# A two-layer hybrid trunk on one core: 25 constant products in the waits of the recurrence's first tile, and 24 more ahead of its last up-projection parts

## The chip, the cores and the metric

The kernel runs as one program on one core of a Trainium2 chip. The metric is the device time of one execution in microseconds (us); lower is better. The core has five engines that run side by side and wait for each other by semaphores: PE (TensorE, matrix products), DVE (VectorE), ACT (ScalarE), POOL (GpSimd) and SP, which issues the transfers. Products land in eight banks of PSUM, called `acc[0..3]` and `pb[0..3]` here.

## What is computed

The reference is one step of a backbone of two layers over 384 tokens (128 context, 256 latent) of width 1024. Cut to what the change touches, a layer is:

```python
x = layer_norm(ALPHA * x + 0.5 * m(2) * swiglu(adaln(x, 0)))
out_a, out_b = gqa(...), differential_attention(...)
S = S * w_t + (S @ -kk_t) (x) (kk_t * a_t) + v_t (x) k_t      # RWKV-7, both directions, 8 heads of 64
up = einsum('btim,imd->btid', [out_a, out_b, out_c], w_up)    # three branches of 512 to 1024
out = sum(sigmoid(gates) * up) @ w_out
x = layer_norm(ALPHA * x + m(5) * out); x = layer_norm(ALPHA * x + 0.5 * m(8) * swiglu(adaln(x, 2)))
```

Here `(x)` is an outer product per head. Everything is float32.

## The kernel before

Activations lie with their channels on the 128 partitions and the 384 tokens in the free dimension. A product with weights is taken as three products of split operands (`mm3`, lines 903 to 907: high by high, low by high, high by low); ACT writes the high part of a weight chunk (line 1733), DVE its low part (line 2328). In the profile such a product reads `L905`, `L906`, `L907`, with 128x384 results. A product of plain float32 operands shows as two records each (a row of `x6` stands for three products).

Per layer the order is: first feed-forward, the input projection, attention with projections as filler, then the recurrence (RWKV-7) and, behind it, the output projection `("w", m)` and the second feed-forward. All orders are written out by hand, one instruction stream per engine.

The recurrence is done in chunks. The 512 channels make four tiles `j = 0..3` of two heads each (`NB` is 4). For a tile PE forms in this order: `gram(j, 0..3)` (products of queries, keys and bonuses, read by ACT and DVE, which mask them), `turn_tok` (transposes of keys by products with a 64x64 identity), `turn_start` (transposes that start the inverse of a triangular matrix), and then six doubling levels (`level_lx0_u1`, `level_u0_lx1`, `level_ut`) that build the inverse. Every product of 64x64 or 64x128 goes through `quads`, so that all of them carry line 1309. In tiles 1 to 3 the scan of the tile before (`scan_right`, `scan_solve`, `scan_update`) is interleaved between these steps on PE. In tile 0 there is no earlier scan, so the same steps stand there alone:

```python
gram(j, 0) ... prepare_decay(j + 1, 0); prepare_decay(j + 1, 1); gram(j, 1)
turn_tok(j, 0, 0); gram(j, 2); turn_start(j, 0); turn_tok(j, 0, 1)
gram(j, 3); turn_tok(j, 1, 0); turn_start(j, 1); level_lx0_u1(j, 1) ...
```

On DVE the reads of the gram products are lines 2730 and 2732 (`gr`), the starting matrices lines 2741 and 2747 to 2750 (`xt`, `xi`), the levels lines 2756 and 2766. ACT takes the triangles `lt` (line 1981), the transposed keys (`copy_tok`, line 1986, semaphore `tok_ready`) and the level products `tl` (line 1991).

Behind the last tile comes the recurrent branch's up-projection. `early_up(m, k)` (line 1105) multiplies tile `k` of the branch for output rows `m`; 18 such parts for `k` 0 to 2 are spread over the last scan by `EARLY_STEPS = (2, 1, 0, 1, 0, 0, 1, 1, 1, 2, 9)`, the last nine of them behind `tile_root`. Then follow the parts for `k = 3`, which wait for the branch's last low part (`brc_ready`, made by POOL at line 2272), and `up(2, 3)`:

```python
early_ups(EARLY_STEPS[2 * NSTEP + 2])
for m in range(EARLY):
    early_up(m, NB - 1)
up(2, KD // 2 - 1, brc_hi, brc_lo)
```

DVE reads the finished rows in turn (line 2624, `guc`), adds them to `merged` (line 2631) and splits the sum, with three `w_lo` splits (line 2328) in between; the output projection on PE (`project_first`, rows with `out_lo`) starts when the last of these splits is done.

Of the kernel before, what the change touches and what calls it, by code (L numbers as in the profile page):

```python
# [29 lines left out]
TOK = TP + TS  # L30
# [226 lines left out]
def build(nc, I, O):  # L257
# [29 lines left out]
    def since(l, s, n):  # L287

        return l * per_layer[s.name] + n
# [7 lines left out]
    with glob:  # L297
# [52 lines left out]
        ident = cst[:, CO_ID:CO_ID + 128]  # L350
# [92 lines left out]
        pb = [glob.enter_context(nc.psum_tensor(f"pb{i}", [128, 512], F32)) for i in range(4)]  # L443
# [77 lines left out]
        def early_bank(m):  # L521
            return pb[(m + 2) % 4]
# [7 lines left out]
        def tok_bank(j, k):  # L530
            return gbank(("u", 1, KD - ACC + k)) if j == 0 else acc[3]
# [183 lines left out]
        with nc.Block() as block:  # L715
# [149 lines left out]
            def _(pe):  # L865
# [21 lines left out]
                for l in range(DEPTH):  # L887
# [99 lines left out]
                    def token_sums(col, of, first):  # L987
# [3 lines left out]
                                           start=first and c == 0, stop=True, skip_group_check=True)  # L991
                        return mm

                    def spread(bank, of):

                        for c in range(NCH):
                            mm = pe.matmul(bank[:, c * 128:(c + 1) * 128], of[:, c:c + 1].to_broadcast([128, 128]), ident,  # L997
                                           start=True, stop=True)
                        return mm
# [393 lines left out]
                    def turn_start(j, d):  # L1393

                        pe.wait_ge(gram_read, since(l, gram_read, 4 * j + 2 + 2 * d))
                        pe.wait_ge(xt0_ready, since(l, xt0_ready, 2 * j + d + 1))
                        for q in range(NQ):
                            mm = quads(pb[d][:, q * CH:(q + 1) * CH], xts[j % 2][:, NQ * d + q, :], id64, True, True)
                            if d == 1:
                                mm = quads(pb[3][:, q * CH:(q + 1) * CH], id64, xts[j % 2][:, NQ + q, :], True, True, True)  # L1400
                        mm.then_inc(xi_t, 1)
# [94 lines left out]
                    def scan_right(j, i):  # L1496

                        chains = scan_chains(i)
                        pe.wait_ge(sp_ready, since(l, sp_ready, 5 * j + (1, 3, 4, 5)[i]))
                        if i == 0:  # L1500
                            pe.wait_ge(tok_ready, since(l, tok_ready, 4 * (j + 1)))
                            for c in chains:
                                state_new(j, c)
                        for s, d, q in chains_held(i):
                            if i == 1:
                                state_new(j, (s, d, q))
                            mm = quads(slot(acc[0], s), ar[:, j % 2, d, q, 0, :], states(j, i)[:, s, :], False, True)
                        mm.then_inc(r_done, 1)
                        if i == 2:
                            pe.wait_ge(spo_ready, since(l, spo_ready, j + 1))  # L1510
                            for c in chains:
                                state_new(j, c)

                    def scan_solve(j, i):

                        if i == 0 and j >= 1:
                            pe.wait_ge(gn_moved, since(l, gn_moved, 2 * j))
                        pe.wait_ge(r_ready, since(l, r_ready, NSTEP * j + i + 1))
                        if i == 0:
                            pe.wait_ge(xt_ready, since(l, xt_ready, 2 * (NL + 1) * (j + 1)))  # L1520
                        for s, d, q in scan_chains(i):
                            out_new(j, i, (s, d, q))
                            mm = quads(slot(acc[0], 4 + s), xts[j % 2][:, NQ * d + q, :], rs[:, s, :], True, True)
                        mm.then_inc(sa_done, 1)
                        if i < 2:
                            old_state(j, i, chains_held(i))
# [84 lines left out]
                    for j in range(NB):  # L1611
# [5 lines left out]
                        if old:  # L1617
                            scan_right(s, 0)
                            scan_solve(s, 0)
                        if nxt:  # L1620
                            prepare_decay(j + 1, 0)
                            prepare_decay(j + 1, 1)
# [4 lines left out]
                        gram(j, 2)  # L1627
                        if old:
                            scan_right(s, 1)
                        turn_start(j, 0)  # L1630
                        if old:
                            scan_solve(s, 1)
                        turn_tok(j, 0, 1)
                        if old:
                            scan_update(s, 1)
                        gram(j, 3)
                        if old:
                            scan_right(s, 2)
                        turn_tok(j, 1, 0)
                        if old:  # L1640
                            scan_solve(s, 2)
                        turn_start(j, 1)
                        if old:
                            scan_update(s, 2)
# [38 lines left out]
                    def early_ups(n):  # L1683
                        for _ in range(n):
                            early_up(*next(pieces))
# [13 lines left out]
                    tile_gate(NB - 1)  # L1699
                    tile_root(NB - 1)  # L1700
                    early_ups(EARLY_STEPS[2 * NSTEP + 2])
                    for m in range(EARLY):
                        early_up(m, NB - 1)
                    up(2, KD // 2 - 1, brc_hi, brc_lo)
# [1297 lines left out]
```

## Time and profile before

| | us |
|---|---|
| median of three runs | 2526.67 |
| lowest, highest | 2526.55, 2532.33 |
| span of the profiled execution | 2519.7 |
| PE busy within the span | 2379.6 (94%) |
| mean granted clock of PE | 0.973 of full speed |

The span runs from the first to the last instruction. The page gives no time of its own for the profiled execution beside the span; the median of the runs is 7.0 us longer than it. One execution holds the recurrence twice, once per layer: its first tile starts at about 718 us and at about 1957 us, its last up-projection parts at 921.8 and 2163.3 us. The granted clock is given as a share of 2.4 GHz; 0.50 is 1.2 GHz.

### The profile page before, as it was taken

What the parts mean: (1) busy time and instruction counts of PE and PEld (TensorE: products, weight loads), DVE (VectorE), ACT (ScalarE), POOL (GpSimd) and SP (SyncE); (2) the same over time, 40 slices, a digit from 0 to 9 for tenths busy, and PEclk for the clock granted to TensorE, in tenths of its full rate; (3) what the DMA queues carried; (4) which work ended last, traced back from release to release, by engine and by line L of the source; (5) the groups of instructions that cost most, each with busy time, mean ns of one, the idle gap of its engine ahead of it and who ended that gap; (6) DMA issues with size and microseconds to landing.
All of it is one profiled execution on the core that took longest, in us unless ns stands there. A gap on an engine that the chain in (4) does not pass through costs nothing.

```text
span 2519.7 us, 56070 instructions
## 1 busy us (share of the span) xinstructions
PE 2379.6 (94%) x23632; PEld 2228.4 (88%) x23632; DVE 1368.0 (54%) x2301; ACT 1031.8 (41%) x1677; POOL 342.1 (14%) x330
## 2 busy tenths in 40 slices
PE   6999999999988889999999999999999788899998
PEld 5899989889977779999988999998899777899998
DVE  3434456477488756344443334655765876554444
ACT  3333244355644435333343333444556343353332
POOL 0000032000033304000120001320000433130002
PEclk8999999999989999999999999999999899999999
DMA  8875634332300023554457765343333000344442
GB/s 286 265 229 177 216 98 134 92 95 85 105 15 4 29 56 114 172 176 125 150 179 237 221 186 182 99 114 91 95 85 92 3 4 29 89 117 128 127 120 86
DMA packets 468550, 309.32 MB, mean 123 GB/s; under 512 B 15330, under 2 KB 427468, under 8 KB 468172
## 3 DMA queue, kind: packets, MB, share of 16 engines
q1 hardware_dynamic: 468032, 305.65, 40.4%
q8 instruction: 187, 3.06, 0.5%
q14 instruction: 63, 0.52, 0.1%
q10 hardware_dynamic: 268, 0.09, 0.0%
HBM read 302.30 MB, written 3.41 MB: 121 GB/s over the span
## 4 chain that ended last, share of the span: by engine, by line
PE 84%; DVE 9%; issue 2%; ACT 2%; DMA 1%; POOL 1%; SPq 1%; DVEq 0%; ACTq 0%; POOLq 0%
PE acc L905 22%; PE acc L906 21%; PE acc L907 21%; PE pb L1309 4%; PE acc L1309 2%; PE pb L982 2%; PE pb L990 1%; DMA raw<-in_ffn_w_in 1%; PE pb L1236 1%; PE pb L997 1%; DVE w_lo L2328 1%; DVE merged L2631 1%; PE pb L905 1%; DVE gr L2732 1%; PE acc L969 0%
## 5 line engine op out<-in xcount | busy, mean ns | idle before, releaser
L905 PE MATMUL acc<-xm_hi,w_hi 128*128 128x384 f32 x2288 | 784.5, 343 | 28.7 <-DVE xm_lo L2338 24.4
L2328 DVE TENSOR_TENSOR w_lo<-raw,w_hi 128x1024 fp32r<-128x1024 f32 (+2 forms) x432 | 533.9, 1236 | 509.5 <-ACT w_hi L1733 501.0
L907 PE MATMUL acc<-xm_hi,w_lo 128*128 128x384 f32 x2288 | 771.3, 337 | 0.0
L906 PE MATMUL acc<-xm_lo,w_hi 128*128 128x384 f32 x2256 | 760.6, 337 | 0.0
L1733 ACT ACTIVATE w_hi<-raw 128x1024 fp32r<-128x1024 f32 (+2 forms) x432 | 446.2, 1033 | 316.1 <-PE acc L907 224.0
L905 PEld LDWEIGHTS acc<-xm_hi,w_hi 128*128 128x128 f32 x2288 | 434.7, 190 | 59.8 <-issue 49.0
L907 PEld LDWEIGHTS acc<-xm_hi,w_lo 128*128 128x128 f32 x2288 | 434.3, 190 | 0.0
L906 PEld LDWEIGHTS acc<-xm_lo,w_hi 128*128 128x128 f32 x2256 | 428.9, 190 | 0.5
L905 PE MATMUL acc<-h_hi,w_hi 128*128 128x384 f32 x704 | 238.9, 339 | 0.0
L907 PE MATMUL acc<-h_hi,w_lo 128*128 128x384 f32 x704 | 237.1, 337 | 0.0
L906 PE MATMUL acc<-h_lo,w_hi 128*128 128x384 f32 x704 | 237.1, 337 | 0.0
L1768 ACT ACTIVATE sa<-acc 128x384 f32<-128x384 f32 x88 | 43.3, 492 | 428.9 <-PE acc L907 428.7
L2192 POOL TENSOR_TENSOR ln_sum<-x 128x384 f32<-128x384 f32 x12 | 17.6, 1470 | 879.4 <-DVE x L2354 879.2
L905 PEld LDWEIGHTS acc<-h_hi,w_hi 128*128 128x128 f32 x704 | 132.4, 188 | 5.0 <-issue 5.0
L906 PEld LDWEIGHTS acc<-h_lo,w_hi 128*128 128x128 f32 x704 | 132.4, 188 | 0.0
L907 PEld LDWEIGHTS acc<-h_hi,w_lo 128*128 128x128 f32 x704 | 132.4, 188 | 0.0
L2440 DVE TENSOR_TENSOR hf<-sa,acc 128x384 f32<-128x384 f32 x88 | 48.8, 555 | 145.9 <-PE acc L907 138.3
L2246 POOL TENSOR_TENSOR ltm<-lt,cst 128x384 f32<-128x384 f32 x80 | 83.7, 1047 | 145.1 <-PE pb L1309 86.4
L2354 DVE SCALAR_TENSOR_TENSOR x<-acc,modv,x 128x128 f32<-128x128 f32 x88 | 32.7, 413 | 108.3 <-PE acc L907 108.1
L1309 PE MATMUL pb<-xi,ltm 64*64 64x64 f32 x1920 | 79.2, 229 | 11.0 <-POOL ltm L2246 4.7
L1309 PE MATMUL pb<-xt,tl 64*64 64x64 f32 x1920 | 79.8, 223 | 5.9 <-issue 5.8
L1991 ACT ACTIVATE tl<-pb 128x384 f32<-128x384 f32 x80 | 39.2, 491 | 111.8 <-PE pb L1309 111.5
(394 smaller groups left out, 3472.9 us busy)
## 6 DMA issues: line engine op xcount, KB each, us to landing
raw<-in_ffn_w_in SPq DMA_DIRECT2D x176, 512.0 KB, 4.1
modw<-in_w_mod SPq DMA_DIRECT2D x69, 1024.0 KB, 6.4
raw<-in_w_in SPq DMA_DIRECT2D x114, 512.0 KB, 4.1
raw<-in_ffn_w_out SPq DMA_DIRECT2D x64, 512.0 KB, 3.8
raw<-in_w_up SPq DMA_DIRECT2D x24, 512.0 KB, 3.6
raw<-in_ffn_w_out SPq DMA_DIRECT2D x26, 384.0 KB, 3.2
raw<-in_w_out SPq DMA_DIRECT2D x16, 512.0 KB, 4.0
modx<-in_w_mod SPq DMA_DIRECT2D x3, 1024.0 KB, 9.3
```

Of the source, the lines that this page charges most:

```text
L905: pe.matmul(out, lhs[0], rhs[0], start=first, stop=False)
L906: pe.matmul(out, lhs[0], rhs[1], start=False, stop=False)
L907: return pe.matmul(out, lhs[1], rhs[0], start=False, stop=last)
L982: mm = pe.matmul(pb[2 if late else 1][32 * k:32 * k + 32, :], cond_at(Q - (LATE_Q if late else PRE_Q), 4 * r + k), slot[:, k, :], start=r ...
L1309: mm = pe.matmul(out[HALVES[1 - i] if cross else hp], lhs[hp], rhs[hp], start=start, stop=stop, skip_group_check=True)
L1733: done(act.activation(w_hi[:, c % SPL, 0:w], raw[:, c % RAW, 0:w], ACT.Copy), hi_done)
L1768: freed(l, act.activation(sa[:, j % 2, :], gbank(ka)[:, 0:TOK], ACT.Silu), ka)
L1991: done(act.activation(tl[:, NQ * d:NQ * d + NQ, :].rearrange("p q s -> p (q s)"), lx_bank(n, d)[:, 0:TOK], ACT.Copy), tl_ready)
L2246: done(pool.tensor_tensor(ltm[:, u, :], lt[:, u, :], over(cst[:, o:o + CH], NQ), ALU.mult), ltm_ready)
L2328: done(dve.tensor_tensor(w_lo[:, c % SPL, 0:w], raw[:, c % RAW, 0:w], w_hi[:, c % SPL, 0:w].bitcast(F32), ALU.subtract), lo_done)
L2354: ins = dve.scalar_tensor_tensor(out=x[:, m, a:b], in0=gbank(key)[:, a:b], scalar=modv[:, 3 * s + 2, m, gi:gi + 1], in1=x[:, m, a:b], op0= ...
L2440: freed(l, dve.tensor_tensor(hf[:, j % 2, :], sa[:, j % 2, :], gbank(kb)[:, 0:TOK], ALU.mult), kb)
```

## The change

PE gets products of the constant identity with itself that nobody reads. A function `constants(bank, n)` writes `n` of them, 128x128 in float32, into the first 128 columns of a bank. In tile 0 alone, 6 stand behind `gram(0, 0)` (into `pb[0]`), 11 ahead of `turn_start(0, 0)`, 5 ahead of `gram(0, 3)` and 3 ahead of `turn_start(0, 1)` (all three into the bank that the first transposed keys have left). The 11 stand behind a wait of their own for ACT's copy of that bank. 24 more stand ahead of the first `early_up(m, 3)`; they go into columns 384 to 511 of a bank of which the up-projection uses columns 0 to 383.

```diff
+                    def constants(bank, n):
+                        for _ in range(n):
+                            pe.matmul(bank[:, 0:128], ident, ident, start=True, stop=True)
 ...
                         if old:
                             scan_right(s, 0)
                             scan_solve(s, 0)
+                        if j == 0:
+                            constants(pb[0], 6)
                         if nxt:
                             prepare_decay(j + 1, 0)
 ...
                         gram(j, 2)
                         if old:
                             scan_right(s, 1)
+                        if j == 0:
+                            pe.wait_ge(tok_ready, since(l, tok_ready, 1))
+                            constants(tok_bank(0, 0), 11)
                         turn_start(j, 0)
 ...
                             scan_update(s, 1)
+                        if j == 0:
+                            constants(tok_bank(0, 0), 5)
                         gram(j, 3)
 ...
                             scan_solve(s, 2)
+                        if j == 0:
+                            constants(tok_bank(0, 0), 3)
                         turn_start(j, 1)
 ...
                     early_ups(EARLY_STEPS[2 * NSTEP + 2])
+                    for _ in range(24):
+                        pe.matmul(early_bank(0)[:, TOK:TOK + 128], ident, ident, start=False, stop=False, skip_group_check=True)
                     for m in range(EARLY):
                         early_up(m, NB - 1)
```

On PE, in the first tile, from the first transposed keys to the second `turn_start`, the order before is this (`pb<-ar,kt` ends a `gram`, `acc<-cst,bt` and `acc<-cst,kt` are `turn_tok`, `pb<-cst,xt` starts a `turn_start`):

```order
L1309 MATMUL acc<-cst,bt 64x64 x12
L1309 MATMUL pb<-ar,bt 64x128 x2
...
L1309 MATMUL pb<-ar,kt 64x128 x2
L1309 MATMUL pb<-cst,xt 64x64 x12
L1309 MATMUL acc<-cst,kt 64x64 x12
L1309 MATMUL pb<-ar,bt 64x128 x2
...
L1309 MATMUL acc<-cst,bt 64x64 x12
L1309 MATMUL pb<-cst,xt 64x64 x2
```

The same place with the change (line 997 is now `constants`, and line 1314 is what line 1309 was):

```order
L1314 MATMUL acc<-cst,bt 64x64 x12
L1314 MATMUL pb<-ar,bt 64x128 x2
...
L1314 MATMUL pb<-ar,kt 64x128 x2
L997 MATMUL acc<-cst 128x128 x11
L1314 MATMUL pb<-cst,xt 64x64 x12
L1314 MATMUL acc<-cst,kt 64x64 x12
L997 MATMUL acc<-cst 128x128 x5
...
L1314 MATMUL acc<-cst,bt 64x64 x12
L997 MATMUL acc<-cst 128x128 x3
L1314 MATMUL pb<-cst,xt 64x64 x2
```

Nothing has changed places; 11, 5 and 3 products stand between the steps that were there.

On PE behind the last tile, the end of the nine early parts and the first part of tile 3 read before:

```order
L906 MATMUL acc<-xm_hi,w_hi 128x384
L907 MATMUL acc<-xm_hi,w_lo 128x384
L905 MATMUL pb<-xm_hi,w_hi 128x384
L906 MATMUL pb<-xm_hi,w_hi 128x384
L907 MATMUL pb<-xm_hi,w_lo 128x384
```

and with the change:

```order
L906 MATMUL acc<-xm_hi,w_hi 128x384
L907 MATMUL acc<-xm_hi,w_lo 128x384
L1717 MATMUL pb<-cst 128x128 x24
L905 MATMUL pb<-xm_hi,w_hi 128x384
L906 MATMUL pb<-xm_hi,w_hi 128x384
L907 MATMUL pb<-xm_hi,w_lo 128x384
```

The 24 stand behind the last early part and ahead of all six parts of tile 3. The orders of the other engines are as they were.

## Rows read from the trace of the kernel before

**Rows 1.** The page's granted TensorE clock in 40 slices of the span.
```profile
PEclk8999999999989999999999999999999899999999
```

**Rows 2.** Stretches, both first tiles: us; PE, PEld, DVE, ACT, POOL busy; clock; DMA; GB/s.
```profile
726.00:728.00 2.00, 0.71 (x14) 0.74 (x16) 1.90 (x4) 0.00 (x0) 0.00 (x0) 0.70 0.00 0
...
740.00:742.00 2.00, 2.00 (x47) 1.39 (x45) 1.38 (x4) 1.63 (x4) 1.00 (x1) 0.88 0.03 8
...
1978.00:1980.00 2.00, 2.00 (x69) 1.93 (x65) 0.56 (x1) 1.13 (x3) 1.39 (x2) 0.62 0.00 0
```

**Rows 3.** Waits of PE, 716 to 750 us: us in total, times, longest.
```profile
PE pb L1309 <- DVE xt L2741: 3.9, 2, 2.9
PE pb L1342 <- DVE gr L2732: 1.8, 1, 1.8
PE pb L1309 <- DVE xi L2747: 1.5, 1, 1.5
```

**Rows 4.** The chain that ended last, layer 0's first tiles: start us, us, what.
```profile
731.22 1.59 PE pb L1309 x24
...
733.33 0.37 DVE gr L2730
...
735.02 2.50 PE pb L1309 x66
...
741.83 1.54 PE pb L1309 x72
...
769.10 0.70 PE pb L1309 x24
```

**Rows 5.** DVE in order of time, ahead of the second `turn_start`: start, us, operation.
```profile
731.70 0.96 DVE L2681 TENSOR_TENSOR_SCAN cs<-cst,sg 128x384 f32<-128x384 f32 x1
```

**Rows 6.** ACT in order of time, the first copy of transposed keys.
```profile
723.85 0.49 ACT L1986 ACTIVATE btok<-acc 128x384 f32<-128x384 f32 x1 [0.24 <-PE acc L1309]
```

**Rows 7.** The chain, three float32 products of 128x128 at the full clock.
```profile
958.79 0.67 PE acc L997 x6
```

**Rows 8.** PE in order of time, six such products at half the clock.
```profile
976.34 2.93 PE L997 MATMUL pb<-cst,ln_st 128*128 128x128 f32 x12 [0.33 <-DVE ln_st L2409]
```

**Rows 9.** Stretches in which DVE's busy time is read: first tile, its end, last parts.
```profile
733.33:743.08 9.75, 8.78 (x254) 8.01 (x252) 7.23 (x15) 4.15 (x8) 3.90 (x4) 0.63 0.01 4
...
749.58:762.32 12.74, 9.06 (x384) 8.40 (x384) 12.07 (x20) 4.45 (x10) 7.79 (x8) 1.00 0.02 4
...
923.13:935.05 11.92, 6.15 (x36) 5.83 (x34) 11.46 (x19) 5.27 (x8) 0.00 (x0) 0.86 0.31 89
```

**Rows 10.** PE in order of time: layer 0's last parts and output projection; layer 1's places.
```profile
921.63 0.34 PE L907 MATMUL acc<-xm_hi,w_lo 128*128 128x384 f32 x1
921.81 0.33 PE L905 MATMUL pb<-xm_hi,w_hi 128*128 128x384 f32 x1
...
935.25 0.66 PE L905 MATMUL pb<-xm_lo,w_hi 128*128 128x384 f32 x1 [5.98 <-DVE w_lo L2328]
...
1966.42 1.23 PE L1309 MATMUL pb<-cst,xt 64*64 64x64 f32 x18 [2.89 <-DVE xt L2741]
...
2163.25 0.33 PE L905 MATMUL pb<-xm_hi,w_hi 128*128 128x384 f32 x1
```

**Rows 11.** POOL in order of time, the branch's last low part.
```profile
920.55 1.02 POOL L2272 TENSOR_TENSOR xm_hi<-osum,xm_hi 128x384 fp32r<-128x384 f32 x1 [17.99 <-ACT xm_hi L2027]
```

**Rows 12.** DVE in order of time, its first read of the last parts.
```profile
923.13 0.55 DVE L2624 SCALAR_TENSOR_TENSOR guc<-gate,pb 128x384 f32<-128x384 f32 x1 [0.29 <-PE pb L907]
```

**Rows 13.** One place of the last tile in layers 0 and 1: the clock of 2 us.
```profile
860.00:862.00 2.00, 2.00 (x71) 2.00 (x65) 1.23 (x3) 0.38 (x1) 0.00 (x0) 0.50 0.00 0
...
2100.00:2102.00 2.00, 2.00 (x110) 2.00 (x102) 1.43 (x4) 0.38 (x1) 0.00 (x0) 1.00 0.03 8
```

**Rows 14.** DVE at that place in layers 0 and 1, with its wait for PE.
```profile
862.95 0.42 DVE L2787 COPY sas<-acc 128x256 f32<-128x256 f32 x1 [1.65 <-PE acc L1309]
...
2101.81 0.42 DVE L2787 COPY sas<-acc 128x256 f32<-128x256 f32 x1 [0.51 <-PE acc L1309]
```

## The prediction

> **What bounds the kernel now.** I read the page first: its line of granted clocks shows four slices below full speed besides the first, two of them where the recurrence's first tiles lie and two at its end [rows 1]. Then I cut those places into stretches of 2 us. In layer 0 the clock falls to half (1.2 GHz) inside 726 to 728 us, while PE is busy 0.71 of 2 us, and is back inside 740 to 742; in layer 1 it is back inside 1978 to 1980 [rows 2]. A stretch at mixed levels tells how much of it was slow: 0.88 of full speed over 2 us is 0.48 us at half, so the slow time ends at 740.48; 0.62 gives 1.52 us, so 1979.52.
>
> The waits of PE there show why it idles: in the first tile it waits for DVE four times, 1.8 us for the masks `gr`, 2.9 and 1.0 (together 3.9) for `xt`, and 1.5 for `xi` [rows 3]. The reader is to see that these are no waits that products could shorten. Up to 731 us the chain runs on DVE. From there it crosses to PE [rows 4], and only from there on does PE's clock cost time.
>
> At the end of the recurrence I looked for the wait that the 24 products would stand in, and PE's timeline does not have it: the last part of tile 2 starts at 921.63, the first part of tile 3 at 921.81 [rows 10], which is the 0.18 us that such products take in a row anyhow. POOL has the operand ready at 920.55 + 1.02 = 921.57 [rows 11]. PE's real idle time, 5.98 us, lies behind these parts, ahead of the output projection [rows 10].
>
> **A product's price.** Three float32 products of 128x128 take 0.67 us on the chain at full clock [rows 7], 0.223 us each; at half clock six take 2.93 us, 0.49 each [rows 8].
>
> **The 25 products of the first tile.** At full clock they take 6 x 0.223 = 1.34 us in the wait of 1.8, 11 x 0.223 = 2.45 in the wait of 2.9, 5 x 0.223 = 1.12 in the 1.5, 3 x 0.223 = 0.67 in the 1.0 [rows 3]. Their cover is DVE's chain, and I cost all at nothing. The tightest are the 11: they also wait for ACT's copy, done at 723.85 + 0.49 = 724.34 [rows 6], so they end near 726.8; `turn_start` waits behind them on PE, but only till 727.29 (in layer 1 it starts at 1966.42 behind the same 2.89 us [rows 10]). If that cover went, or the clock were at half before, 5 and 3 would need 2.45 and 1.47 us, about 1.0 and 0.5 more than their waits.
>
> What they can give back is half of the time that PE spends at half clock on the chain. Two pieces:
>
> - `gram(0, 3)`: 24 products, 1.59 us from start to end at half clock; 24 of the same form at full clock are a piece of 0.70 us [rows 4]. DVE's next read came at 733.33 [rows 4], but DVE itself is busy with a scan until 731.70 + 0.96 = 732.66 [rows 5]. So the saving is 733.33 - 732.68 = 0.65 us, not 0.89.
> - From 735.02 to 741.83, PE is on the chain without a break [rows 4], slow until 740.48: 5.46 us, at full clock 2.73. From that comes what the other engines then hold up. DVE was busy 7.23 us in the 9.75 us from 733.33 to 743.08 [rows 9]; with about 0.03 us between its 15 instructions it has 2.1 us to give there. Its `xi` at 743.08 had some 0.4 us of slack to the PE step behind it. I take 2.4 us.
>
> Together 3.0 us. The upper bound is 0.65 + 2.73 = 3.4, the lower one with DVE's slack alone 0.65 + 2.1 = 2.7; below that lies only the case that the clock falls anyhow (a rival). Layer 1 has the same waits and is slow as long: again 3.0. What comes next is DVE, busy 12.07 of 12.74 us from 749.58 on [rows 9], and it moves as a whole, so nothing of the gain should be lost there.
>
> **The 24 products.** Behind them on PE stand all parts of tile 3. With no wait to fill, the first part starts 24 x 0.223 = 5.35 us later, at about 927.2. DVE waits for it: its first read at 923.13 stood 0.29 us for PE [rows 12], and from there to 935.05, where the output projection is freed, DVE is busy 11.46 of 11.92 us [rows 9]. A chain that full starts later and ends later by the same amount. ACT's and DVE's next weight splits stand behind these reads in their programs and move along. Does the clock give some of it back? The 5.98 us idle behind the parts stays as long, since both its ends move, so the clock should fall there as before. I cost the edit at 5.3 us per layer. Bounds: below, if a product cost one of its two records, 24 x 0.11 = 2.7; above 5.4, since the clock in 923 to 929 is full. At half clock it would be 24 x 0.49 = 11.8, which I leave out because PE is busy without a break ahead of it.
>
> The price is the one place where a page speaks differently. The Trainium skill, "TensorE: Matmul & The Clock Gate", section "Back-to-back issue gap", gives about 81 ns for a 128-column product with its weight load; by that figure 24 would cost an estimated 1.9 us and the sum would come to 2 x (1.9 - 3.0) = -2.2 us. The chain shows 0.223 us for this kind, plain float32 [rows 7], and the measurement decides.
>
> **The sum.** Per layer -3.0 + 5.3 = +2.3 us, over both +4.6. The profiled span of 2519.7 becomes 2524.3; the median stood 7.0 us above that span, so 2526.67 + 4.6 gives 2531.3 us, 0.18% more. A measurement of this kernel tells 0.3% (7.6 us) from no change; this is inside it.
>
> **Rivals.**
>
> - *The clock falls all the same (slower).* Place: between the 5 products and `turn_start(0, 1)`. At full clock the two steps ahead of the 5 take half of what they took, so about 1.5 us of the wait for `xi` stays open behind the 5, and 1.2 us behind the 3. If the clock falls in one of these, PE starts 735's work slow, and the 2.4 us are gone in that layer; if already ahead of `gram(0, 3)`, all 3.0. For it: the same wait in the same step of the last tile kept the clock in layer 1 and lost it in layer 0 (1.00 and 0.50 in the 2 us behind it [rows 13]), so where a wait falls in time decides, and the products do not rule it out. Against: these gaps are shorter than the 2.9 us at which it fell here. It decides from a lost gain of about 1.5 us per layer on. Both layers: 10.6 - 1.3 = +9.3, up to +10.6, so 2536.0 to 2537.3; one layer: +7.0, 2533.7. Chance 0.22.
> - *The 24 are cheap, or stand in a wait after all.* At one record each, 2.7 us, the sum is 2 x (2.7 - 3.0) = -0.6, 2526.1; if they cost nothing it is -6.0, 2520.7. For it only the products' two overlapping records; against it the piece of 0.67 us for three and the missing wait [rows 7, 10, 11]. Chance 0.09, of which nothing-at-all 0.03; even that stays inside 7.6 us unless flips of the next kind help.
> - *Later falls of the clock move.* The fall in the last tile of layer 0 made DVE wait 1.65 us where it waited 0.51 in layer 1 [rows 14], so each fall that comes or goes is worth about 1.1 us. All of the recurrence moves earlier by 3 us, so two or three of them can flip: +-2 us around any case. Chance that this decides the sign of the difference: 0.12, between 2525 and 2528.
>
> **How the numbers follow.** The forecast (gain in both layers, 24 at full price) has 0.57. Its own spread is +-2.5 us, 2528.8 to 2533.8. Reaching to both other ends, the range is 2525.0 (cheap products or favourable flips) to 2537.5 (gain lost in both layers); what is left out beyond is below 0.15. Slower by over 0.3% (above 2534.3) takes half of the first rival and the upper edge of the forecast: 0.22. Faster by over 0.3% (below 2519.1) needs free products and luck: 0.04. The rest, 0.74, is within.
>
> **What would show it.** Right: granted clock 1.00 from 718 to 745 us and in the same place of layer 1; PE's `gram(0, 3)` still starting near 731.2, `turn_start(0, 1)` near 734.4 instead of 735.0, and the step that started at 741.83 starting near 738.8. Then PE busy with 24 products for 5.3 us ahead of `early_up(0, 3)`, DVE's first `guc` waiting some 5 us for PE, the idle time ahead of the output projection still about 6 us. It would be wrong if the clock column shows 0.50 again in 728 to 742, if `prepare_decay`, `turn_start` or `gram(0, 3)` start late behind the products, or if the stretch from the last tile-2 part to the output projection (13.6 us) does not grow by 5 us.

## The result, and the profile after

The changed kernel takes 2532.74 us (median of 22 runs, 2526.28 to 2536.47) against 2527.96 us for the kernel before, run beside it (22 runs, 2519.24 to 2535.40). The ratio is 1.0018 [1.0011, 1.0025]: slower by 2.8 to 6.3 us. The forecast was 2531.3 us, 4.6 us slower and inside the 0.3% (7.6 us) named in the prediction; that is what came. With 22 runs of each kernel the loss itself is clear of noise.

The two profiled executions differ by more, 2519.7 and 2529.1 us of span. One execution of each says little about 5 us: the profile before came from one of the quicker runs of its kernel (a second profile of the same kernel, below, spans 2523.8). So the totals are taken from the medians, and the traces only show where time lies.

The page's line of granted clocks has no digit below 9 behind the first; in [rows 1] the slices that hold the two first tiles have one (63 us each, the 12th and the 32nd):

```profile
PEclk8999999999999999999999999999999999999999
```

**The first tile.** Stretches of 2 us in layer 0; the columns are those of [rows 2], the last three being clock, DMA share and GB/s.

```profile
724.00:726.00 2.00, 1.82 (x22) 1.66 (x22) 1.86 (x5) 0.00 (x0) 0.00 (x0) 1.00 0.00 0
726.00:728.00 2.00, 2.00 (x55) 1.93 (x51) 1.86 (x5) 0.49 (x1) 0.00 (x0) 1.00 0.00 0
728.00:730.00 2.00, 0.82 (x15) 0.66 (x18) 1.90 (x4) 0.00 (x0) 0.00 (x0) 1.00 0.00 0
...
740.00:742.00 2.00, 1.79 (x89) 1.68 (x93) 1.24 (x3) 1.32 (x4) 0.98 (x1) 1.00 0.03 8
```

The clock is 1.00 throughout, also in 728 to 730, where PE is busy only 0.82 of 2 us. The waits of PE in 714 to 748 us, against [rows 3]:

```profile
PE pb L1314 <- DVE xi L2763: 1.2, 1, 1.2
PE pb L1314 <- issue: 1.1, 1, 1.1
PE pb L1314 <- DVE xt L2757: 0.9, 2, 0.7
...
PE pb L1347 <- DVE gr L2748: 0.2, 1, 0.2
```

The waits of 1.8 and 2.9 us for `gr` and `xt` have shrunk to 0.2 us each; the ones behind the 5 and the 3 products are 1.2 and 0.7 us. One wait is new: 1.1 us that no engine ends ("issue"; what ends it is read below). PE in order of time shows the products in their places (L997; two records each):

```profile
717.69 1.60 PE L997 MATMUL pb<-cst 128*128 128x128 f32 x12
...
722.88 2.72 PE L997 MATMUL acc<-cst 128*128 128x128 f32 x22
725.78 0.74 PE L1314 MATMUL pb<-cst,xt 64*64 64x64 f32 x18 [0.18 <-DVE xt L2757]
...
727.16 1.38 PE L997 MATMUL acc<-cst 128*128 128x128 f32 x10
729.72 0.33 PE L1314 MATMUL pb<-ar,bt 64*64 64x128 f32 x2 [1.18 <-DVE xi L2763]
...
731.22 0.94 PE L997 MATMUL acc<-cst 128*128 128x128 f32 x6
732.88 0.27 PE L1314 MATMUL pb<-cst,xt 64*64 64x64 f32 x2 [0.72 <-DVE xt L2757]
```

Each stands inside its wait: what follows is still released by DVE. In this execution layer 0 began its first `gram` at 716.88 us, 1.51 us earlier than in the profile before, so times from here on are compared after taking 1.51 off.

**The last up-projection parts.** PE in order of time, layer 0, then the same place in layer 1, against [rows 10]:

```profile
920.78 0.34 PE L907 MATMUL acc<-xm_hi,w_lo 128*128 128x384 f32 x1
920.96 5.52 PE L1717 MATMUL pb<-cst 128*128 128x128 f32 x48
926.24 0.42 PE L905 MATMUL pb<-xm_hi,w_hi 128*128 128x384 f32 x1
...
939.77 0.66 PE L905 MATMUL pb<-xm_lo,w_hi 128*128 128x384 f32 x1 [5.98 <-DVE w_lo L2344]
...
2164.96 5.52 PE L1717 MATMUL pb<-cst 128*128 128x128 f32 x48
2170.23 0.42 PE L905 MATMUL pb<-xm_hi,w_hi 128*128 128x384 f32 x1
```

The 24 products start 0.18 us behind the part ahead of them, with no wait, and the first part of tile 3 starts 926.24 - 920.78 = 5.46 us behind the last of tile 2, where it was 0.18. DVE's first read now waits 5.63 us for PE, against 0.29 in [rows 12]:

```profile
927.64 0.55 DVE L2640 SCALAR_TENSOR_TENSOR guc<-gate,pb 128x384 f32<-128x384 f32 x1 [5.63 <-PE pb L907]
```

The idle time ahead of the output projection is still 5.98 us, and from the last tile-2 part to that projection it is 18.99 and 18.98 us in the two layers, where it was 13.62 and 13.63.

### The profile page after: what moved, and what is told of

It is laid out like the page before. It is cut to its first block, busy times and chain, and to the rows that moved or that the text cites. A ratio compares the mean times of both kernels' runs of the same rounds, so it can differ in the third digit from the quotient of the medians.

```text
span 2529.1 us, 56462 instructions
## 1 busy us (share of the span) xinstructions
PE 2395.8 (95%) x23828; PEld 2243.2 (89%) x23828; DVE 1369.9 (54%) x2301; ACT 1031.9 (41%) x1677; POOL 339.8 (13%) x330
## 4 chain that ended last, share of the span: by engine, by line
PE 84%; DVE 10%; issue 2%; ACT 2%; DMA 1%; POOL 1%; SPq 0%; DVEq 0%; ACTq 0%; POOLq 0%
PE acc L905 22%; PE acc L906 21%; PE acc L907 21%; PE pb L1314 4%; PE acc L1314 2%; PE pb L982 2%; PE pb L990 1%; DVE w_lo L2344 1%; PE pb L1241 1%; PE pb L1002 1%; DVE merged L2647 1%; PE pb L905 1%; DMA modx<-in_w_mod 1%; DVE gr L2748 1%; PE pb L1261 0%
```

## Experiments

Eleven kernels, each timed against the kernel before. They change only products whose results nobody reads; the computation is whole in all of them. "24 only", "the moved 24 only" and "11 only" are the kernel before with products added; the others are edits of the change. Of these, the kernels named after the first tile, "wide in both places" and "6 and 11 only" lack the 24 ahead of the last parts; below, only the first cut of code shows that edit. The theories that the expectations name:

- **A**, the prediction: the first tile gives 3.0 us per layer, the 24 cost 5.3 us per layer.
- **B**: the first tile gives nothing, and the 24 cost about half.
- **C**: the stretch up to the output projection is paced by DVE, whatever PE's clock behind it.
- **S**: at full clock PE outruns the delivery of its instructions, so added instructions cost by their count.
- **P**: what is given back behind the first tile is the pace of DVE and POOL, or of PE at full clock, whatever was added.
- **G**: without the 5 and the 3, the clock falls in the waits behind them (the prediction's first rival). **H**: the 11 alone keep it.

| kernel | median, us | before beside it, us | ratio |
|---|---|---|---|
| change | 2532.74 | 2527.96 | 1.0018 [1.0011, 1.0025] |
| first tile only | 2523.10 | 2527.18 | 0.9983 [0.9974, 0.9992] |
| 24 only | 2533.03 | 2527.18 | 1.0027 [1.0018, 1.0037] |
| 48 in place of 24 | 2543.14 | 2527.18 | 1.0064 [1.0052, 1.0077] |
| 24 moved behind `up(2, 3)` | 2517.65 | 2527.18 | 0.9968 [0.9956, 0.9980] |
| the moved 24 only | 2518.00 | 2528.31 | 0.9965 [0.9953, 0.9976] |
| first tile, 8 wide products | 2517.54 | 2528.31 | 0.9965 [0.9954, 0.9977] |
| first tile, narrow products | 2520.60 | 2528.31 | 0.9973 [0.9961, 0.9985] |
| wide in both places | 2511.87 | 2528.31 | 0.9948 [0.9928, 0.9968] |
| first tile, 6 and 11 only | 2520.50 | 2526.13 | 0.9977 [0.9968, 0.9986] |
| first tile, 11 only | 2521.02 | 2526.13 | 0.9983 [0.9974, 0.9992] |
| kernel before, again | 2525.53 | 2526.13 | 1.0003 [0.9991, 1.0016] |

### The two halves of the change

The change without the 24, and the 24 without the rest:

```diff
-                    for _ in range(24):
-                        pe.matmul(early_bank(0)[:, TOK:TOK + 128], ident, ident, start=False, stop=False, skip_group_check=True)
```

> The 25 products of the first tile alone, without the 24. Theory A (the first tile gives 3.0 us per layer through the clock, the 24 cost 5.3 us per layer on the chain): 6.0 us under the kernel before, ratio 0.9976. Rival B (the first tile gives nothing that lasts, since the trace of the changed kernel shows the gain of layer 0 gone by the end of its recurrence, and the 24 cost half of their duration): no difference, 1.0000. Both expect the granted clock at 1.00 throughout the first tile.

Measured: 2523.10 us, 0.9983 [0.9974, 0.9992], a gain of 4.3 us [2.0, 6.6]. That is 2.15 us per layer; A's 3.0 lies inside the interval, B's nothing outside it.

```diff
                     early_ups(EARLY_STEPS[2 * NSTEP + 2])
+                    for _ in range(24):
+                        pe.matmul(early_bank(0)[:, TOK:TOK + 128], ident, ident, start=False, stop=False, skip_group_check=True)
                     for m in range(EARLY):
```

> The 24 products ahead of the last up-projection parts alone, the first tile as before. Theory A: 10.6 us over the kernel before, ratio 1.0042, the first part of tile 3 starting 5.3 us after the last part of tile 2 in each layer, and still about 6.0 us idle ahead of the output projection. Rival B (they cost half of their duration): about 5 us, 1.0020.

Measured: 2533.03 us, 1.0027 [1.0018, 1.0037], a loss of 6.9 us [4.5, 9.4]. In its trace the first part of tile 3 starts 5.45 and 5.46 us behind the last of tile 2, as after the change. Two layers at 5.28 would be 10.6; the interval ends a little short of that, and it holds B's 1.0020 as well. So this run by itself doesn't decide between A's price and B's; the next one does. The two halves have opposite signs.

### Twice the 24, and the same 24 in the real wait

```diff
-                    for _ in range(24):
+                    for _ in range(48):
                         pe.matmul(early_bank(0)[:, TOK:TOK + 128], ident, ident, start=False, stop=False, skip_group_check=True)
```

> The changed kernel with 48 products in place of 24 ahead of the last up-projection parts. Theory A: another 10.6 us over the changed kernel, 15.2 us over the kernel before, ratio 1.0060. Rival B: another 5 us, about 1.0040.

Measured: 2543.14 us, 1.0064 [1.0052, 1.0077]. PE in order of time:

```profile
922.10 10.88 PE L1717 MATMUL pb<-cst 128*128 128x128 f32 x96
932.74 0.42 PE L905 MATMUL pb<-xm_hi,w_hi 128*128 128x384 f32 x1
...
946.27 0.66 PE L905 MATMUL pb<-xm_lo,w_hi 128*128 128x384 f32 x1 [5.98 <-DVE w_lo L2344]
```

From the products' start to the first part it is 10.64 us for 48 and 5.28 for 24: 0.22 us each, and not one of them is hidden. Against the first tile alone, 48 cost 2543.14 - 2523.10 = 20.0 us in two layers, 10.0 per layer. B's 1.0040 lies below the interval; with that, B falls in both its halves. The idle time behind keeps its 5.98 us, however late it starts. That is the prediction's chain argument, twice as far.

Then the same 24, behind the last part instead of ahead of the first:

```diff
-                    for _ in range(24):
-                        pe.matmul(early_bank(0)[:, TOK:TOK + 128], ident, ident, start=False, stop=False, skip_group_check=True)
 ...
                     up(2, KD // 2 - 1, brc_hi, brc_lo)
+                    open_group(("w", 0))
+                    for _ in range(24):
+                        pe.matmul(gbank(("w", 0))[:, 0:128], ident, ident, start=True, stop=True)
```

> The first tile's products as in the change, and the 24 moved behind the last up-projection parts, into PE's idle time of 5.98 us ahead of the output projection. Theory A: they cost nothing there, the clock stays at 1.00, and the output projection's first products, 3.3 us at half clock in the kernel before, take half: 1.6 us less per layer. With the first tile 9.2 us under the kernel before, ratio 0.9964. Rival C (the output projection's start is paced by DVE and the weight splits, not by PE's clock): no gain from the 24, same time as the first tile's products alone.

Measured: 2517.65 us, 0.9968 [0.9956, 0.9980], a gain of 5.1 to 11.1 us with products that lost time where they stood ahead of tile 3's parts. PE in order of time:

```profile
929.73 0.34 PE L907 MATMUL acc<-xm_hi,w_lo 128*128 128x384 f32 x1
929.90 5.52 PE L1721 MATMUL pb<-cst 128*128 128x128 f32 x48
936.03 0.41 PE L905 MATMUL pb<-xm_lo,w_hi 128*128 128x384 f32 x1 [0.61 <-DVE w_lo L2345]
936.28 0.34 PE L906 MATMUL pb<-out_lo,w_hi 128*128 128x384 f32 x1
```

The products fill the wait to 0.61 us, and the next products take 0.34 us a record. After the change, at the same place, the records took 0.52 us and the stretches read:

```profile
936.00:938.00 2.00, 0.00 (x0) 0.00 (x0) 1.90 (x5) 1.66 (x3) 0.00 (x0) 0.59 0.22 67
938.00:940.00 2.00, 0.23 (x1) 0.26 (x2) 1.97 (x3) 0.44 (x1) 0.00 (x0) 0.50 0.00 0
940.00:942.00 2.00, 2.00 (x7) 2.00 (x8) 1.90 (x5) 0.52 (x1) 0.00 (x0) 0.50 0.60 162
```

The clock falls in the idle time and the output projection starts at half. With the products behind, it starts at full:

```profile
936.00:938.00 2.00, 1.97 (x11) 2.00 (x12) 1.93 (x4) 0.53 (x1) 0.00 (x0) 1.00 0.38 114
```

So the clock's gain lies in PE's own products behind the wait, not in the wait. C falls. The moved 24 alone, in the kernel before:

```diff
                     up(2, KD // 2 - 1, brc_hi, brc_lo)
+                    open_group(("w", 0))
+                    for _ in range(24):
+                        pe.matmul(gbank(("w", 0))[:, 0:128], ident, ident, start=True, stop=True)
```

> The kernel before with the 24 products in PE's idle time ahead of the output projection alone. Theory A: the clock stays at 1.00 there and the output projection's first products take half, 1.6 us less per layer, 3.2 us less in all, ratio 0.9987. Rival C: no difference, 1.0000; what the run with both had below the first tile alone would then be its own scatter.

Measured: 2518.00 us, 0.9965 [0.9953, 0.9976]. That is 8.9 us [6.1, 11.9], where A said 3.2. In the three traces with products in this wait (24 or, below, 8 wide ones) the rest of a layer behind it is about 2.2 us shorter in the mean than in the ten others, which scatter by some 3 us; that makes some 4.4 us of the 8.9. Where the rest of this kernel's gain lies its trace doesn't settle.

### What is given back behind the first tile

The traces gave this table (worked out from starts of PE's rows, layers 0 and 1): from the first `turn_start` to the first step on line 1357 of the change (`prepare_rate`, 736.68 us in layer 0), from there to the next step on line 1347 (`prepare_decay`, 761.26 us), and the sum of both, as the mean of the two layers.

| kernel | to `prepare_rate`, us | on to `prepare_decay`, us | sum, mean |
|---|---|---|---|
| before | 13.62, 13.58 | 22.44, 22.68 | 36.16 |
| before, again | 13.68, 11.54 | 22.37, 24.84 | 36.22 |
| 24 only | 11.53, 13.18 | 23.20, 22.36 | 35.13 |
| the moved 24 only | 13.62, 13.30 | 22.44, 22.39 | 35.88 |
| change | 10.90, 10.89 | 24.58, 24.03 | 35.20 |
| 48 in place of 24 | 10.90, 11.48 | 24.45, 23.94 | 35.39 |
| 24 moved behind `up(2, 3)` | 10.89, 10.89 | 24.42, 23.46 | 34.83 |
| first tile only | 10.89, 10.90 | 24.41, 24.71 | 35.46 |
| narrow products | 10.89, 10.90 | 24.68, 24.18 | 35.33 |
| 8 wide products | 11.24, 10.90 | 22.74, 23.90 | 34.39 |
| wide in both places | 11.54, 11.08 | 23.66, 22.54 | 34.41 |
| 6 and 11 only | 12.37, 11.34 | 23.27, 22.68 | 34.83 |
| 11 only | 12.19, 10.38 | 23.16, 22.39 | 34.06 |

The first four rows have no product in the first tile. After the change the first stretch gains 2.7 us, where the prediction's two pieces made 3.0; the second gives 1.4 to 2.1 us of it back. The waits of PE in that second stretch, layer 0, before the change (740 to 764 us):

```profile
PE pb L1309 <- POOL ltm L2246: 1.4, 2, 0.8
PE acc L1309 <- DVE xt L2764: 1.3, 1, 1.3
PE pb L1309 <- DVE xi L2756: 0.9, 3, 0.5
```

and after it (736 to 762 us):

```profile
PE pb L1314 <- issue: 2.0, 3, 1.1
PE pb L1314 <- DVE xi L2772: 1.8, 5, 0.8
PE acc L1314 <- DVE xt L2780: 0.7, 1, 0.7
PE pb L1314 <- POOL ltm L2262: 0.6, 1, 0.6
```

2.0 us of waits that no engine ends ("issue") have appeared. PE stops inside a step: of the 48 records of two interleaved groups of products the trace shows 39 ahead of a pause of 1.07 us and 7 behind it. DVE waits for these products. Its order of time is below, the same read of a level (`xi`) and the same operation on `kt` before and after the change, whose lines are 16 further down:

```profile
747.07 0.55 DVE L2756 TENSOR_TENSOR xi<-xi,pb 128x384 f32<-128x384 f32 x1
...
752.09 0.56 DVE L2699 TENSOR_TENSOR kt<-kt,cmix 128x384 f32<-128x384 f32 x1
```

```profile
744.10 0.56 DVE L2772 TENSOR_TENSOR xi<-xi,pb 128x384 f32<-128x384 f32 x1 [1.39 <-PE pb L1314]
...
749.41 1.25 DVE L2715 TENSOR_TENSOR kt<-kt,cmix 128x384 f32<-128x384 f32 x1
```

Taken from the first `gram`, DVE runs 2.71 us earlier than before up to the instruction ahead of that `xi`, and 1.46 behind it. A second pause (0.40 us) takes another 0.37; `kt`, at 1.25 us in place of 0.56, takes 0.69. In layer 1 two waits for PE behind such pauses (1.74 and 1.61 us) take 1.2 and 1.4, part of which comes back where the trace before has pauses of its own (1.4 us).

What ends the pauses can be read from the transfers. The queue q8 that brings PE its instructions moved 187 packets before and 189 after, 3.06 and 3.10 MB, 16 KB each. In 740 to 752 us it moved three; the line of GB/s, in 40 slices of 0.3 us, shows their starts (741.2, 745.4 and 749.6):

```profile
GB/s 0 0 0 0 55 0 0 0 0 0 0 0 0 0 0 0 0 0 55 0 0 0 0 0 0 0 0 0 0 0 0 0 55 0 0 0 0 0 0 0
q8 instruction: 3, 0.05, 1.4%
```

and PE goes on after its two pauses there at

```profile
743.59 0.27 PE L1314 MATMUL pb<-tl,xt 64*64 64x64 f32 x1 [1.07 <-issue]
...
748.03 0.27 PE L1314 MATMUL pb<-tl,xt 64*64 64x64 f32 x2 [0.40 <-issue]
```

1.35 and 1.47 us after the ends of the first two packets (742.24 and 746.56). This holds throughout: in the two recurrences of all 13 traces PE has 258 such pauses of 0.3 us or more, and every one ends 1.2 to 1.6 us after the end of a q8 packet. Of PE's 507 other waits of that length 50 end there. So these pauses end with the delivery of PE's instructions. From one to the next it is some 126 product records or a multiple of that. An estimate from the chain of before: 72 records take 1.54 us at full clock (the piece of 741.83 [rows 4]) and 2.22 mostly at half (the piece that starts at 738.76), so 126 take about 2.7 and 3.9 us. The packets start 3.2 us apart at the least, 3.9 in the median. So at half clock PE uses its instructions about as fast as they come here, and at full clock faster.

That PE outruns the delivery was theory S. S adds that each added instruction costs, so that fewer, wider products should be better and more, narrower ones worse. First wide ones, 8 in place of 25:

```diff
-                        for _ in range(n):
-                            pe.matmul(bank[:, 0:128], ident, ident, start=True, stop=True)
+                        for w in {6: (384, 384), 11: (384, 384, 384, 256), 5: (320, 320), 3: (384,)}[n]:
+                            pe.matmul(bank[:, 0:w], ident, cst[:, CO_ID:CO_ID + w], start=True, stop=True)
```

> The first tile's products alone (no 24), with the same work in a third of the instructions: 8 wide products in place of 25 (128x384, 128x320 or 128x256 each, 2 x 384, 3 x 384 + 256, 2 x 320, 384 columns in the four places). The runs so far show 2.7 us gained up to the first prepare_rate (13.6 to 10.9 us from turn_start), and 1.6 us lost again from there to the next prepare_decay (22.6 to 24.2 us), in PE's waits that no engine ends. Theory S (PE outruns the delivery of its instructions, and the 100 added per layer bring that forward by about 1.6 us): with 64 fewer, that stretch comes back to about 23.2 us, and the kernel to 6.3 us under the one before, ratio 0.9975. Rival P (the loss is the pace of DVE and POOL, which are next, or of PE at full clock, whatever was added): the stretch stays at 24.2 us and the time at that of the first tile's products alone, 0.9983.

Then narrow ones, four times the instructions (800 added to the program, where the 25 add 200):

```diff
-                        for _ in range(n):
-                            pe.matmul(bank[:, 0:128], ident, ident, start=True, stop=True)
+                        for _ in range(2 * n):
+                            quads(bank[:, 0:CH], id64, id64, True, True)
```

> The first tile's products alone (no 24), with the same work in four times the instructions: each product of 128x128 replaced by four of 64x64, two pairs side by side. 300 more instructions per layer. Theory S: PE's unexplained waits grow; an instruction packet of 16 KB (256 instructions of 64 bytes) comes about every 4 us there, so the recurrence takes up to 4.7 us per layer longer than with the products as they are, and the kernel lands 0 to 5 us above the one before, ratio 1.000 to 1.002. Rival P: as with the first tile's products alone, 0.9983.

Measured: wide 2517.54 us, 0.9965 [0.9954, 0.9977]; narrow 2520.60 us, 0.9973 [0.9961, 0.9985]. The wide ones are quick, but the narrow ones are not slower than the 25 (0.9983), and their second stretch, 24.68 and 24.18 us, is that of the 25. Added instructions do not cost by their count, so S falls in that form. P misses as well: with wide products it expected 24.2 us and 0.9983, and the second stretch took 22.74 and 23.90. Which pauses fall into the stretch is what differs. Over both layers of the 13 traces, a second stretch with 1.4 us of pauses or less took 22.4 to 23.2 us, one with 1.8 us or more 23.2 to 24.8. Why the wide products leave fewer of them there in layer 0 (1.1 us) and not in layer 1 (2.7) isn't shown.

The wide products of the first tile together with 8 wide ones in the wait ahead of the output projection:

```diff
                     up(2, KD // 2 - 1, brc_hi, brc_lo)
+                    open_group(("w", 0))
+                    for _ in range(8):
+                        pe.matmul(gbank(("w", 0))[:, 0:384], ident, cst[:, CO_ID:CO_ID + 384], start=True, stop=True)
```

> The wide products of the first tile, and 8 wide ones (128x384) in PE's idle time ahead of the output projection, in place of the 24 ahead of the last up-projection parts. Theories A and S: 6.3 + 3.2 = 9.5 us under the kernel before, ratio 0.9962. Rivals P and C: 4.3 us under it, 0.9983.

Measured: 2511.87 us, 0.9948 [0.9928, 0.9968]. This is the best of all and quicker than both kernels, by 8.1 to 18.2 us against the one before.

### The kernel before, again

The kernel before without any edit.

> The kernel before, unchanged, run as if it were a new one: what the comparison shows for no difference, and a second profile of it. If its first profile was a quick execution (span 2519.7 us, where the runs have a median of 2527 to 2528 us), the second has a span of about 2525 us and the extra lies outside the recurrence. Ratio 1.0000, interval holding 1.

It was run for a second profile, since the first one came from a quick execution. 2525.53 us, 1.0003 [0.9991, 1.0016]; its profiled execution took 2525.57 us for a span of 2523.8. So 1.8 us lie around a span, and most of the 7.0 between the first profile and the median was a quick execution. The recurrence, from `turn_start` to the last tile-2 part, took 194.34 and 196.65 us in the first profile and 197.40 and 197.76 here, 4.2 more; the stretches outside it differ by -2.7, +3.2 and -0.6 us and cancel. The expectation had the extra outside the recurrence; it lies in it. And the fall of the clock was not where it was before in layer 1:

```profile
1968.00:1970.00 2.00, 0.00 (x0) 0.03 (x1) 1.86 (x5) 0.00 (x0) 0.00 (x0) 1.00 0.00 0
1970.00:1972.00 2.00, 2.00 (x44) 2.00 (x46) 1.90 (x4) 0.00 (x0) 0.00 (x0) 0.52 0.00 0
...
1976.00:1978.00 2.00, 1.03 (x32) 0.87 (x33) 1.81 (x5) 0.49 (x1) 1.00 (x1) 0.77 0.00 0
```

Here it was slow from 1970.1 to 1976.9 us, 6.8 us, where it was 13.7 us (726.8 to 740.48 in [rows 2]) in both layers of the first profile and in layer 0 of this one. With those 6.8, `prepare_rate` came after 11.54 us instead of 13.6, and 24.84 us followed instead of 22.4: an execution without any product gave back its whole gain in the same place, with 2.4 us of "issue" pauses. The kernel with the 24 alone has the same short slow time in layer 0:

```profile
728.00:730.00 2.00, 1.01 (x22) 1.04 (x26) 1.86 (x5) 0.00 (x0) 0.00 (x0) 0.77 0.03 8
...
734.00:736.00 2.00, 1.75 (x36) 1.56 (x28) 1.28 (x3) 0.48 (x2) 0.93 (x1) 0.53 0.00 0
```

There 11.53 us were followed by 23.20, with 1.3 us of pauses, so only 0.8 of the 2.1 us was lost again. What is given back needs no added product; how much it is differs between executions with the pauses.

### Without the 5 and the 3

```diff
-                        if j == 0:
-                            constants(tok_bank(0, 0), 5)
                         gram(j, 3)
 ...
-                        if j == 0:
-                            constants(tok_bank(0, 0), 3)
                         turn_start(j, 1)
```

> The first tile's products without the 5 and the 3 (6 and 11 stay; no 24). At full clock PE then stands idle for about 2.4 us ahead of gram(0, 3) and 1.5 us ahead of the second turn_start, in place of 1.2 and 0.7 us. Theory G (a wait of that length still loses the clock, depending on where it falls in time: the prediction's first rival): the clock shows 0.50 behind it in at least one layer, and there the 10.9 us from turn_start to prepare_rate become about 13. Rival H (the wait of 2.9 us is the one that lost the clock, and the 11 alone mend it): 1.00 throughout and 10.9 us in both layers. Time as with the first tile's products alone, 0.9983, under H; up to 0.9995 under G.

Measured: 2520.50 us, 0.9977 [0.9968, 0.9986]. Layer 0's stretches:

```profile
732.00:734.00 2.00, 0.16 (x6) 0.02 (x2) 1.86 (x5) 0.49 (x1) 0.00 (x0) 1.00 0.00 0
734.00:736.00 2.00, 1.35 (x26) 1.38 (x28) 1.93 (x3) 0.00 (x0) 0.00 (x0) 0.54 0.00 0
```

Without the 5, PE does next to nothing from 732 to 734 (its wait for `xi` is 2.5 us), and the clock falls at 734.2. In layer 1, at the same step behind the same wait, it stayed at 1.00. Then without the 6 as well:

```diff
-                        if j == 0:
-                            constants(pb[0], 6)
```

> The first tile's 11 products alone, without the 6, the 5 and the 3 (no 24). Theory G: as without the 5 and the 3, or worse, since the wait of 1.8 us ahead is open again; 0.50 in at least one layer. Rival H: 1.00 throughout, 10.9 us from turn_start to prepare_rate in both layers, ratio 0.9983.

Measured: 2521.02 us, 0.9983 [0.9974, 0.9992]. In layer 0 the clock fell at the same step again; in layer 1 it fell earlier, behind the 1.8 us wait for `gr` that the 6 had filled:

```profile
734.00:736.00 2.00, 2.00 (x38) 2.00 (x40) 1.41 (x2) 0.32 (x1) 0.00 (x0) 0.50 0.00 0
...
1962.00:1964.00 2.00, 2.00 (x50) 1.72 (x43) 1.91 (x3) 1.23 (x3) 1.35 (x3) 0.57 0.00 0
1964.00:1966.00 2.00, 2.00 (x30) 1.67 (x23) 1.92 (x3) 0.82 (x2) 0.84 (x1) 0.57 0.00 0
```

There `turn_start` came 10.07 us behind the first `gram`, where it is 8.9 in every other layer of all traces; the table above begins behind that loss. G is right, in one layer of the first kernel and in both of the second; H falls. Yet each slow time was 3.4 us instead of the 13.7 before, and both kernels are as quick as the one with all 25, as far as can be told (their intervals hold its 0.9983). So the 11 alone bring as much as could be measured of the gain of the 25.

## Why the prediction was right

The number, 2531.3 us, and its range held, and so did the mechanism of both parts: products in PE's waits keep its clock up, and products where PE has no wait delay the chain by their whole length. One step between them did not hold.

**The 25 cost nothing in their waits: right.** All four groups end before the release of what stands behind them, and the 25 without the rest made the kernel quicker.

**The clock stays at full: right.** It was 1.00 in both first tiles, in all 14 layers with products in all four waits. The first rival, that it falls all the same behind the 5 or the 3, did not come; its gaps were there (1.2 us and 0.7, where it had said about 1.5 and 1.2). The run without the 5 and the 3 shows the danger with longer gaps: behind 2.5 us without products the clock fell in one layer of two.

**The gain in the two pieces: right, a little high.** With the 1.51 us taken off, `gram(0, 3)` was to start at 729.7, `turn_start(0, 1)` at 732.9 and the step of 741.83 [rows 4] at 737.3 us. They started at 729.72, 732.88 and 737.59. From the first to the second it is 0.63 us won for 0.65 forecast; from `turn_start(0, 1)` to the step behind `prepare_rate` 6.81 us became 4.71, 2.10 won for 2.4, which is the bound that DVE's slack set. One reading was off without touching the term: the piece of 0.70 us [rows 4] is not the whole step, since `gram(0, 3)` took 0.89 us at full clock (729.72 to 730.61); DVE's scan set the bound, as the prediction said.

**"Nothing of the gain should be lost" afterwards: wrong.** This is the step that failed. The prediction let DVE, busy 12.07 of 12.74 us, move as a whole [rows 9], and put at nothing what PE would lose ahead of it. DVE's own run did move, but DVE came to it late: it waited for PE, which paused for its instructions once it ran at full clock. The stretch from `prepare_rate` to the next `prepare_decay` grew by 2.14 us in layer 0 and 1.35 in layer 1, and of 2.7 us won 0.6 and 1.3 were left. In layer 0, 1.6 of the 2.1 went in two waits of DVE behind such pauses and 0.7 in one DVE operation that took 1.25 us instead of 0.56, whose cause stays open. Timed alone, the first tile's term is -2.15 us per layer [-3.3, -1.0]; that interval does not exclude the -3.0, so the loss is shown by the traces and not by the time. Nor do the traces place the whole timed gain: the sums of the table are 35.85 us in the mean without products and 35.24 with all 25 at 128x128 or narrower, 0.6 apart.

**The 24 at 5.3 us: right on the chain.** 5.28 us per layer in the trace, 0.22 each with 48, and the output projection starts 5.4 us later behind the last tile-2 part. The time of the kernel with the 24 alone, 6.9 us [4.5, 9.4] for two layers, is less than that makes; 48 against the first tile alone cost 20.0, near twice 10.6. Where the difference in the first of these lies no trace shows. Their price was where rows and a page differed. The rows' 0.223 us decided it; by the estimate of 1.9 us for 24 the change would have been no slower. The Trainium skill has a factor for plain float32 on another page, "FP8 and Floating Point Precision", section "TensorE Precision Notes": true float32 takes four passes through the array. Four times 128 columns at 2.4 GHz is an estimate of 0.213 us, and the trace agrees, at 0.220.

**The idle time stays and the clock falls there as before: right**, 5.98 us in all the traces that have no products in it (to 0.01 us).

**The sum.** By the parts as timed, -4.3 [-6.6, -2.0] and +6.9 [4.5, 9.4] make +2.6 us; the change itself measured +4.6 [2.8, 6.3], as forecast. Both terms were timed smaller than the -6.0 and +10.6 of the forecast and in part offset each other, so how closely the number was met is partly luck; the sign and the size rest on the mechanism. Adding the difference to the median was sound, but the profile it was worked out from was a quick execution. One reading was wrong without touching a term: [rows 1] has two low slices besides the first, not four; the falls in the last tile are seen in the 2 us stretches alone [rows 13].

## What to carry to other kernels

A product that fills a wait pays by the clock of the work behind it, so ask two things before placing it: does PE really idle there (the start of the next product against the end of the last, not the semaphore in the code), and does PE's work behind the wait run at half clock on the path? Here the same 24 products delayed the output projection by 5.3 us per layer where they stood 7.3 us of PE's work ahead of the true gap, and helped inside it. And a gain read on one stretch has to be followed through the next ones in a trace: where a stage was slow it may have hidden a limit of the next, here the delivery of PE's instructions. A timed run of that part alone gives its worth.

## What the runs showed of the hardware

- Plain float32 products of 128x128 cost 0.22 us each in long rows (24 in 5.28, 48 in 10.64), whether or not anybody reads them.
- The same code with the same waits loses the clock in one layer and keeps it in the other: with the 5 and the 3 left out the fall came in layer 0 and not in layer 1; with the 11 alone it came behind different waits in the two. In the four traces without products in the first tile (the kernel before twice, the 24 only, the moved 24 only) that tile was slow for 13.7 us in five layers (once in two parts), 10.2 in one and 6.8 in two. A single profile does not tell how long a stage will be slow.
- PE pauses in the recurrence, with no wait for another engine, and goes on 1.2 to 1.6 us after the end of a 16 KB packet of its instruction queue (258 pauses of 0.3 us or more out of 258; 4.7 to 10.7 us of them per recurrence). The Trainium skill, "Runtime: NRT & Kernel Launch", section "Instruction fetch mechanics", says that instructions are fetched in blocks of 16 KiB while earlier ones run and that what crossing a block costs is mostly hidden. The packets agree in size (3.10 MB in 189); behind these rows of 64x64 products the cost is not hidden. 600 more instructions in the waits ahead did not lengthen the stretch.
- 24 products in an idle gap of 6 us gained 8.9 us [6.1, 11.9], 25 of the same size in the gaps of the first tile 4.3 [2.0, 6.6]. The intervals just meet, and 8 wide products in the first tile's gaps also gained 8.9 [5.8, 11.6].
